# Sample attention of a decoder step, one batch row at a time: keys turned in place by VectorE, keys and values streamed in turn

## The chip, the cores and the metric

One core of a Trainium2 chip. The metric is the device time of one launch in microseconds. Engines are named as the profile names them: PE is TensorE (PEld its weight loads), DVE is VectorE, ACT is ScalarE, POOL is GpSimd, SP issues most of the loads. A "q" behind a name is that engine's instruction queue, where DMA issues and register work show.

## The reference

One layer of a hybrid decoder, for 256 prompt tokens and for 8 sample rows of 4 new tokens each, in float32. A half-weighted SwiGLU block, a mixing layer, a second half-weighted SwiGLU block, each behind an RMSNorm that is modulated by an adaLN product, and a last norm. The mixing layer has two groups of heads on the same normalised input: a gated delta rule (4 heads of 128, a causal convolution of width 4, one matrix state per head and row) and a block-sparse attention (8 heads of 64). For the sample rows the attention reads 2048 past keys and values from a paged cache:

```python
k_full = cache_k[page_table[:, : j * ppb]].reshape(b, j, MOBA_BLOCK, h, hd)
kmean = jnp.mean(k_full.astype(jnp.float32), axis=2)
gate = jnp.einsum("bqhd,bnhd->bqhn", q.astype(jnp.float32), kmean)
_, idx = lax.top_k(gate, n_sel)            # 3 of 8 blocks of 256 keys, per row, token and head
...
l_sel = selected_logits(q, k_sel, t, idx, slopes)
return attend_merged(l_sel, v_sel, l_own, v_own)   # one softmax over the chosen blocks and the new tokens
```

A page is 128 keys of 8 x 64 numbers, 256 KB; each of the 8 rows has 16 key pages and 16 value pages, 64 MB in all. The kernel computes all 2048 logits of a row, gets a block's gate from the sum of its logits, and masks the blocks that aren't chosen.

## The kernel before, in words

The program has one instruction stream per engine, written out by hand; what an engine does next is the order of its lines, and semaphores tie the streams together. The stages on the core are: adaLN and the first SwiGLU block (to about 290 us), the norm and the input projection (to 404), attention and delta rule (404 to 670), output projection (to 702), the second SwiGLU block.

Attention and delta rule are two loops.

The key loop (L1062, 64 steps of TensorE) takes the rows in two groups of four, and the keys of a group block by block. A step transposes eight 128 x 128 pieces of key pages (L704) into two PSUM banks; ScalarE copies the one (L1454) and VectorE the other (L1844) to SBUF; `logits` (L997) multiplies with the queries of four rows side by side, 32 columns of the array each. On every third step of four a piece of the prompt's own attention is woven in: `attention` (L967) on TensorE, `biased` (L1763) and `normalise` (L1754) on VectorE, exponentials on ScalarE. `block_logits` (L1779) takes maxima and sums, `selection` (L1789) ranks the eight blocks of a group's four rows at once with 12 operations, `probabilities` (L1436) makes the exponentials.

The delta rule (533 to 670 us) solves a triangular system in seven levels for nine (head, chunk) problems: each level is products on TensorE (L1177, L1186, L1190) and their evacuation on VectorE (L1922, L1960, L1974, L1975). Between the levels stand calls of `values(n)` (L1020): TensorE transposes probabilities and multiplies them with value pages (L1045). The four states of 1 MB each come in by loads on ScalarE's queue (L1504).

Pages are loaded one by one, half of them by SP and half by GpSimd: `page` (L531) reads the page number from a table into a register (L533) and issues one DMA of 128 partitions x 2 KB (L534). The keys have slots for three blocks, the values a ring; `stream_rest` (L552) waits for the transposes (`s_kt`) or the value products (`s_PV`) that free a slot. All keys go ahead of all values. The output weights and the second block's tiles follow on SP.

`copied(step)` is the wait for the evacuation of a delta rule step, one semaphore (`s_ge`) counted in the order of the steps. `released` is the wait for a weight slot of the projection before.

## Time and profile before

| | us |
|---|---|
| median of 3 runs | 934.43 (931.87 to 934.54) |
| the profiled execution | 935.48 |
| its span in the trace | 933.8 |
| PE busy | 857.8 |
| DVE busy | 501.7 |
| ACT busy | 304.7 |
| POOL busy | 114.2 |

The span is the time from the first to the last event that the profiler recorded; the 1.7 us beside it lie around it. Busy time of an engine is the sum over its instructions; an engine can be busy 92% of the span and still not be what the end waits for in a given stage, so the stages are looked at one by one. The granted clock is what the chip allowed TensorE in a stretch, as a share of its full 2.4 GHz; 0.50 is 1.2 GHz.

### The profile page before, as it was taken

What the parts mean: (1) busy time and instruction counts of PE and PEld (TensorE: products, weight loads), DVE (VectorE), ACT (ScalarE), POOL (GpSimd) and SP (SyncE); (2) the same over time, 40 slices, a digit from 0 to 9 for tenths busy, and PEclk for the clock granted to TensorE, in tenths of its full rate; (3) what the DMA queues carried; (4) which work ended last, traced back from release to release, by engine and by line L of the source; (5) the groups of instructions that cost most, each with busy time, mean ns of one, the idle gap of its engine ahead of it and who ended that gap; (6) DMA issues with size and microseconds to landing.
All of it is one profiled execution on the core that took longest, in us unless ns stands there. A gap on an engine that the chain in (4) does not pass through costs nothing.

```text
span 933.8 us, 19596 instructions
## 1 busy us (share of the span) xinstructions
PE 857.8 (92%) x7432; PEld 751.2 (80%) x7432; DVE 501.7 (54%) x961; ACT 304.7 (33%) x499; POOL 114.2 (12%) x197
## 2 busy tenths in 40 slices
PE   4799999999997999989999848898897999999996
PEld 3589999998997999966656524565776999999996
DVE  1454444544356667567656666658446655555363
ACT  1333232332324335553433611000224334333231
POOL 2000000000021000032212222230130000000021
PEclk9899999999999999999999998999998999999998
DMA  9979878785855251467768698898391554444401
GB/s 321 370 260 384 282 267 302 255 319 212 301 185 181 91 181 45 138 238 255 241 226 273 206 363 282 306 330 316 86 339 38 181 180 157 144 152 157 158 1 51
DMA packets 122163, 204.83 MB, mean 219 GB/s; under 512 B 7548, under 2 KB 56982, under 8 KB 121970
## 3 DMA queue, kind: packets, MB, share of 16 engines
q1 hardware_dynamic: 104976, 163.08, 50.6%
q0 software_dynamic: 11648, 38.45, 12.1%
q10 hardware_dynamic: 5474, 2.39, 1.0%
q8 instruction: 46, 0.75, 0.3%
q14 instruction: 19, 0.16, 0.0%
HBM read 199.01 MB, written 4.88 MB: 218 GB/s over the span
## 4 chain that ended last, share of the span: by engine, by line
PE 83%; DVE 5%; DMA 3%; issue 2%; ACTq 2%; ACT 2%; POOL 1%; POOLq 1%; DVEq 0%; SPq 0%
PE bank L741 19%; PE bank L743 18%; PE bank L742 18%; PE bank L704 9%; PE bank L723 4%; PE bank L1005 3%; PE bank L1241 3%; DMA kv<-in_cache_v 2%; ACTq L1504 2%; PE bank L1045 1%; DMA wring<-in_w_ada 1%; DVE wring_rounded L1579 1%; PE bank L1190 1%; POOLq L533 1%; PE bank L1186 1%
## 5 line engine op out<-in xcount | busy, mean ns | idle before, releaser
L741 PE MATMUL bank<-hn_rounded,kv_rounded 128*128 128x288 f32 x928 | 279.8, 301 | 16.2 <-DVE xs_rounded L1619 8.1
L742 PE MATMUL bank<-xs_rounded,kv_rounded 128*128 128x288 f32 x928 | 277.1, 299 | 0.0
L743 PE MATMUL bank<-hn_rounded,wring_rounded 128*128 128x288 f32 x928 | 276.2, 298 | 0.0
L1579 DVE TENSOR_TENSOR wring_rounded<-wring,kv_rounded 128x1024 fp32r<-128x1024 f32 (+1 forms) x164 | 188.3, 1198 | 71.4 <-ACT kv_rounded L1300 71.3
L1300 ACT CAST kv_rounded<-wring 128x1024 fp32r<-128x1024 f32 (+1 forms) x164 | 158.5, 1025 | 165.4 <-PE bank L743 112.4
L741 PEld LDWEIGHTS bank<-hn_rounded,kv_rounded 128*128 128x128 f32 x928 | 177.4, 191 | 19.5 <-issue 10.7
L743 PEld LDWEIGHTS bank<-hn_rounded,wring_rounded 128*128 128x128 f32 x928 | 178.0, 192 | 0.0
L742 PEld LDWEIGHTS bank<-xs_rounded,kv_rounded 128*128 128x128 f32 x928 | 177.8, 192 | 0.0
L741 PE MATMUL bank<-region_rounded,kv_rounded 128*128 128x288 f32 x352 | 104.8, 298 | 1.6 <-DVE modT L1571 1.6
L742 PE MATMUL bank<-region_rounded,kv_rounded 128*128 128x288 f32 x352 | 103.8, 295 | 0.0
L743 PE MATMUL bank<-region_rounded,wring_rounded 128*128 128x288 f32 x352 | 103.5, 294 | 0.0
L1633 DVE TENSOR_TENSOR sgate<-sgate,bank 128x288 f32<-128x288 f32 x44 | 20.0, 454 | 133.4 <-PE bank L743 121.8
L741 PEld LDWEIGHTS bank<-region_rounded,kv_rounded 128*128 128x128 f32 x352 | 65.9, 187 | 2.5 <-DVE modT L1571 2.0
L1844 DVE COPY wring<-bank 128x512 f32<-128x512 f32 x64 | 44.1, 689 | 43.3 <-PE bank L704 42.3
L743 PEld LDWEIGHTS bank<-region_rounded,wring_rounded 128*128 128x128 f32 x352 | 66.3, 188 | 0.0
L742 PEld LDWEIGHTS bank<-region_rounded,kv_rounded 128*128 128x128 f32 x352 | 66.1, 188 | 0.0
L1454 ACT COPY wring<-bank 128x512 f32<-128x512 f32 x64 | 37.3, 584 | 71.9 <-PE bank L704 71.9
L1267 ACT ACTIVATE sgate<-bank 128x288 f32<-128x288 f32 x44 | 18.1, 412 | 106.4 <-PE bank L743 106.4
L704 PEld LDWEIGHTS bank<-const,kv 128*128 128x128 f32 x352 | 38.2, 142 | 17.7 <-ACT wring L1454 12.4
L704 PE MATMUL bank<-const,kv 128*128 128x128 f32 x352 | 48.4, 281 | 0.0
L641 POOL TENSOR_TENSOR xs<-h 128x288 f32<-128x288 f32 x21 | 14.0, 668 | 257.5 <-DVE h L1657 257.1
L534 POOL DMA_DIRECT2D kv<-in_cache_v x64 | 34.4, 537 | 84.7 <-issue 50.7
(269 smaller groups left out, 973.0 us busy)
## 6 DMA issues: line engine op xcount, KB each, us to landing
wring<-in_ffn_up SPq DMA_DIRECT2D x44, 1024.0 KB, 7.7
wring<-in_w_ada SPq DMA_DIRECT2D x36, 1024.0 KB, 10.9
wring<-in_ffn_down SPq DMA_DIRECT2D x16, 1024.0 KB, 7.3
kv<-in_cache_v SPq DMA_DIRECT2D x64, 256.0 KB, 5.0
kv<-in_cache_v POOLq DMA_DIRECT2D x64, 256.0 KB, 5.1
wring<-in_w_in SPq DMA_DIRECT2D x14, 1024.0 KB, 6.4
kv<-in_cache_k SPq DMA_DIRECT2D x44, 256.0 KB, 4.5
kv<-in_cache_k POOLq DMA_DIRECT2D x44, 256.0 KB, 4.7
```

Of the source, the lines that this page charges most:

```text
L534: eng.dma_start(dst, cache[which][bass.ds(p, 1), :, :].rearrange("a p n -> (a p) n")).then_inc(landed, 16)
L704: return nc.tensor.transpose(out, in_, ident[0:n, 0:n])
L723: m = nc.tensor.matmul(out[32 * g:32 * g + 32, 0:P], cT[:, k, :], wring[:, slot, k, g * P:(g + 1) * P], start=(k == 0), stop=(k == KD - 1) ...
L741: nc.tensor.matmul(out, hi, rhs_hi, start=start, stop=False)
L742: nc.tensor.matmul(out, hi, rhs_lo, start=False, stop=False)
L743: return nc.tensor.matmul(out, lo, rhs_hi, start=False, stop=stop)
L1005: ins = mm(ps[4][32 * b4:32 * b4 + 32, 0:BLK], Qbd[:, c, 4 * (n // NBLK) + b4, :], ktb[:, c % 2, b4 // 2, (b4 % 2) * BLK:(b4 % 2 + 1) * BL ...
L1241: m = mm(ps[4 * (1 - g) + i][:, 0:TOK], wo[g][:, k, i * P:(i + 1) * P], mix[:, k, :], start=(k == 4), stop=(k == 3))
L1300: nc.scalar.copy(whiR[:, u % 2, c, :], wring[:, n % RING, c, :]).then_inc(s_whi, 1)
L1454: nc.scalar.copy(ktb[:, m % 2, 0, :], ps[2 * (m % 2)][:, :]).then_inc(s_ktA, 1)
L1579: v.tensor_tensor(wringR[:, slot, c, :], wring[:, slot, c, :], whiR[:, u % 2, c, :], ALU.subtract).then_inc(s_wlo, 1)
L1844: v.tensor_copy(ktb[:, m % 2, 1, :], ps[2 * (m % 2) + 1][:, :]).then_inc(s_ktD, 1)
```

## The change

The sample attention goes row by row. The work is cut in 61 turns (`portion`): for each row "A" for either half of its keys, "T", and "D" for each of its four value quads; the first row's gate and exponentials are turns of their own ("G", "E"). `turns(point)` says which turns stand at which of 34 points in the program; every engine calls `attend(point)` at the same points and does its part of these turns. Points 0 to 9 lie in a loop of the prompt's attention alone, 10 to 32 in the delta rule with 1.5 turns each, and the turns left over (43 to 60) stand after it, ahead of the output projection.

A quad is four pages, 1 MB. SP issues all of them, in the order k0 k1 v0 k2 v1 ... v7, into a ring of six slots and four more slots at the start; `load_quad` reads four page numbers at once. A value page goes to 128 partitions as before; a key page goes to 32 partitions, 8 KB in each. `keys_turned` has VectorE transpose a key quad of 128 x 2048 in place, in blocks of 32 x 32 (four per row, 32 in all); the 512 transposes on TensorE and the 128 copies are gone. `logits(b, half)` is 16 products of 256 columns with weights that GpSimd spreads from the queries (`query_weights`). ScalarE copies the logits out with sums, two small products make the gates, `selection(b)` ranks one row on VectorE, ScalarE makes five exponentials, TensorE transposes them, and `values(b, q)` multiplies 16 times 128 columns.

Beside that: evacuations of 19 delta rule steps go from VectorE to ScalarE (`BY_ACT`; the semaphore is split in two); the masks of the levels and of the decay, the q product and some small products go from VectorE to GpSimd; the products `spare_products(4)` are issued after the second and the third norm's sums, and eight of 256 columns ahead of the first SwiGLU block, and nothing reads their results. The state loads stay on ScalarE's queue. The output weights wait for the value products of row 7, the second block's tiles for the delta rule and the last row.

The diff, cut (indentation shortened):

```diff
-KU = 12
-PHASE = NB * NBLK
+NQ = PAST // PAGE // 4
+QRING = 6
...
+stream = [("k", 0), ("k", 1)]
+for b in range(NB):
+    stream += [("v", b), ("k", b + 2)] if b + 2 < NB else [("v", b)]
+place = {(kind, b, q): 4 * i + q for i, (kind, b) in enumerate(stream) for q in range(4)}
+def quad_slot(n):
+    return QRING + n if n < 4 else (n - 4) % QRING
+def quad(n, count=1):
+    slot = quad_slot(n)
+    if slot < 4:
+        return kvf[:, 2048 * slot:2048 * (slot + count)]
...
+def turns(point):
+    cuts = (0, 2, 3, 3, 4, 4, 5, 6, 7, 8, 9)
+    def upto(i):
+        return cuts[i] if i <= 10 else 9 + 3 * (i - 10) // 2
+    return range(upto(point), upto(point + 1))
...
+POINTS = 34
+LAST = 4 + 7 * NB + 1
+def portion(k):
+    if k < 4:
+        return (("A", 0, 0), ("A", 0, 1), ("G", 0), ("E", 0))[k]
+    b, r = divmod(k - 4, 7)
+    if r == 0:
+        return "T", b
+    if r < 3:
+        return "A", b + 1, r - 1
+    return "D", b, r - 3
...
+BY_ACT = {("row", 0), ("row", 1), ("row", 2), ("kt", 0), ("kt", 1), ("kt", 2), ("W", 2), ("us",), ("os",), ("W", 1),
+          ("U0",), ("S1",), ("V1",), ("o0",), ("o1",), ("rms", 0), ("rms", 1), ("rms", 2), ("rms", 3)}
...
-    p = eng.value_load(ptab[0:1, bass.ds(table, 1)], min_val=0, max_val=NPHYS - 1)
-    eng.dma_start(dst, cache[which][bass.ds(p, 1), :, :].rearrange("a p n -> (a p) n")).then_inc(landed, 16)
-def k_step(eng, y, k, table):
-    for x in range(4):
-        page(eng, table + 2 * x + y, k_unit(k % 3, x)[:, y, :], 0, s_kv[y][4 * (k % 3) + x])
...
+    def load_quad(n):
+        (kind, b), q = stream[n // 4], n % 4
+        _, pages = nc.values_load_multi_w_load_instructions(ptab[0:1, 16 * b + 4 * q:16 * b + 4 * q + 4], engines=[mybir.EngineType.SP],
+                                                            min_val=0, max_val=NPHYS - 1)
+        for pi in (0, 2, 1, 3):
+            rows = cache[kind == "v"][bass.ds(pages[pi], 1), :, :]
+            if kind == "k":
+                dst, src = quad(n)[32 * pi:32 * pi + 32, :].rearrange("p (t n) -> p t n", t=4), rows.rearrange("a (t l) n -> l (a t) n", t=4)
+            else:
+                dst, src = page_rows(b, q, pi), rows.rearrange("a p n -> (a p) n")
+            sp.dma_start(dst, src).then_inc(s_qd[quad_slot(n)], 16)
+    for n in range(4 * len(stream)):
+        if n in (0, 2):
+            sp.wait_ge(*released(("in", 3 + n // 2)))
+        elif n in (4, 6):
+            sp.wait_ge(*released(("in", 3 + n // 2)))
+        elif n == 8:
+            sp.wait_ge(s_cg, 1)
+            sp.wait_ge(s_csil, CC)
+        elif n >= 10:
+            (kind, b), q = stream[(n - QRING) // 4], (n - QRING) % 4
+            if kind == "k":
+                sp.wait_ge(s_lg, 2 * b + q // 2 + 1)
+            else:
+                sp.wait_ge(s_PV, 4 * b + q + 1)
+        load_quad(n)
+    for g in range(2):
+        sp.wait_ge(s_PV, 28 + 2 * g)
         for k in range(2):
             sp.dma_start(wo[g][:, 4 * k:4 * k + 4, :], wout[:, 4 * k:4 * k + 4, 512 * g:512 * g + 512]).then_inc(s_wo[g], 16)
...
+    def query_weights(b):
+        if b >= 2:
+            pool.wait_ge(s_lg, 2 * b - 2)
+        elif b == 0:
+            pool.wait_ge(s_qz, 2)
+        for hh in range(2):
+            out = W[b % 2][:, hh, :, :].rearrange("p f (x i t) -> p f x i t", x=4, i=2)[:, :, :, hh, :]
+            ins = nc.gpsimd.tensor_tensor(out, Q4[:, hh, :, b, :].unsqueeze(2).to_broadcast([P, 8, 4, NT]),
+                                          cst("pim").unsqueeze(1).unsqueeze(3).to_broadcast([P, 8, 4, NT]), ALU.mult)
+        ins.then_inc(s_W, 1)
...
+    def spare_products(n):
+        for _ in range(n):
+            mm(ps[6][:, :], ones, const[:, lay["lev"][0]:lay["lev"][0] + 512], start=True, stop=True)
...
+    def logits(b, half):
+        pe.wait_ge(s_X, 4 * b + 2 * half + 2)
+        if half == 0:
+            pe.wait_ge(s_W, b + 1)
+            if b:
+                pe.wait_ge(s_PTe, b)
+        for j in range(4):
+            for c in range(4):
+                m = mm(ps[5][32 * c:32 * c + 32, BLK * half:BLK * half + BLK], W[b % 2][:, j // 2, 2 * c + j % 2, :],
+                       keys(b, half)[:, :, :, 4 * c + j, :], start=(j == 0), stop=(j == 3), tile_position=(0, 32 * c))
+        m.then_inc(s_lg, 1)
...
+    def values(b, q):
+        pe.wait_ge(*quad_landed(place[("v", b, q)]))
+        if q == 0:
+            pe.wait_ge(s_PTe, b + 1)
+            if b:
+                pe.wait_ge(s_om, b)
+            else:
+                pe.wait_ge(s_zero, 1)
+        for pi in range(4):
+            for c in range(4):
+                m = mm(ps[7][32 * c:32 * c + 8, 0:P], PT[:, q, 32 * c + 8 * pi:32 * c + 8 * pi + 8],
+                       page_rows(b, q, pi)[:, c * P:(c + 1) * P], start=(q == 0 and pi == 0), stop=False, tile_position=(0, 32 * c))
+        m.then_inc(s_PV, 1)
...
-    for m in range(4 * 2 * NBLK):
-        n, c = m // 4, m % 4
-        for pair in range(2):
-            pe.wait_ge((s_ktA, s_ktD)[pair], m + 1)
-            for x in range(2):
-                if c == 0:
-                    for y in range(2):
-                        pe.wait_ge(s_kv[y][4 * (n % 3) + 2 * pair + x], 16 * (n // 3 + 1))
-                for y in range(2):
-                    ins = T(ps[2 * (c % 2) + pair][:, x * BLK + y * PAGE:x * BLK + (y + 1) * PAGE],
-                            k_unit(n, 2 * pair + x)[:, y, c * P:(c + 1) * P], P)
-            ins.then_inc(s_kt, 1)
-        if c == 2:
...
+    def attend_turn(k):
+        what, b = portion(k)[0:2]
+        if what == "A" and b < NB:
+            logits(b, portion(k)[2])
+        elif what == "G":
+            gates(b)
+        elif what == "T":
+            if b:
+                m = gathered(b - 1)
+            if b < NB:
+                transposed(b)
+            else:
+                m.then_inc(s_c6, 1)
+        elif what == "D":
+            values(b, portion(k)[2])
+            if portion(k)[2] == 0 and b + 1 < NB:
+                gates(b + 1)
+    def attend(point):
+        for k in turns(point):
+            attend_turn(k)
+    for s in range(HM + 2):
+        attention(s)
+        if s < 8:
+            qk_sum(s)
+        attend(s)
...
+    def logits_out(b):
+        act.wait_ge(s_lg, 2 * b + 2)
+        for q in range(NQ):
+            ins = fn(LP[b % 2][:, q, :], ps[5][:, q * P:(q + 1) * P], ACT.Copy, accum_out=gts[:, q:q + 1])
+        ins.then_inc(s_ev, 1)
+    def exponentials(b):
+        act.wait_ge(s_sel, b + 1)
+        for q in range(NQ):
+            fn(LP[b % 2][:, q, :], LP[b % 2][:, q, :], ACT.Exp, bias=nb[:, q:q + 1], accum_out=rsum[:, q:q + 1])
+        fn(pown, sown[:, b, :], ACT.Exp, bias=mbT[:, 0:1], accum_out=rsum[:, NQ:NQ + 1]).then_inc(s_pe, 1)
...
-        v.tensor_copy(ktb[:, m % 2, 1, :], ps[2 * (m % 2) + 1][:, :]).then_inc(s_ktD, 1)
...
+    def keys_turned(b, half):
+        for q in (2 * half, 2 * half + 1):
+            n = place[("k", b, q)]
+            dve.wait_ge(*quad_landed(n))
+            v.transpose(quad(n), quad(n)).then_inc(s_X, 1)
+    def selection(b):
+        dve.wait_ge(s_G, b + 1)
+        L = LP[b % 2]
+        v.tensor_copy(Gs, ps[6][:, 0:8]).then_inc(s_gs, 1)
+        v.tensor_tensor(L.rearrange("p q n -> p (q n)"), L.rearrange("p q n -> p (q n)"), cst("biasQ"), ALU.add)
+        dve.wait_ge(s_gs, b + 1)
+        other = Gs.unsqueeze(1).to_broadcast([P, NQ, 8])
+        mine = Gs[:, 0:NQ].unsqueeze(2).to_broadcast([P, NQ, 8])
+        v.tensor_tensor(cmpA, other, mine, ALU.is_gt)
+        own(v.tensor_tensor(cmpB, other, mine, ALU.is_equal))
+        own(v.tensor_tensor(cmpB, cmpB, cst("earl").rearrange("p (q n) -> p q n", q=NQ), ALU.mult))
...
+    def level_mask(l):
+        for x in range(3 if l < 2 else 2):
+            pr = probs(x)
+            g.tensor_tensor(NTl[:, pr[0]:pr[-1] + 1, :], AN[:, pr[0]:pr[-1] + 1, 1, :],
+                            lev[:, l, :].unsqueeze(1).to_broadcast([P, len(pr), P]), ALU.mult).then_inc(s_ntl, 1)
+    pool.wait_ge(*copied(("gram", 4)))
```

## Rows read from the trace of the kernel before

**Rows 1.** Windows by stage: stretch, length, busy us of each engine, granted clock, DMA, GB/s.
```profile
404.00:533.00 129.00, 125.62 (x1180) 80.10 (x1174) 80.37 (x183) 58.61 (x126) 31.99 (x60) 0.99 0.71 238
533.00:670.00 137.00, 109.98 (x939) 71.91 (x935) 86.47 (x204) 13.42 (x37) 34.11 (x63) 0.95 0.81 283
670.00:702.00 32.00, 31.28 (x128) 24.24 (x128) 14.28 (x29) 8.78 (x8) 12.35 (x16) 1.00 1.04 321
```

**Rows 2.** TensorE's timeline, both ends of the stage: start, length, line, tiles, idle before.
```profile
403.64 1.49 PE L962 MATMUL bank<-region,adasb 128*32 128x32 f32 x64 [1.90 <-DVE wring L1748]
...
670.53 1.69 PE L1241 MATMUL bank<-hn,kv 128*128 128x288 f32 x6 [0.60 <-issue]
```

**Rows 3.** Lines by form, 404 to 533: count, busy us, mean ns, idle before.
```profile
L704 PE MATMUL bank<-const,kv 128*128 128x128 f32 x352 | 48.4, 281 | 0.0
L1844 DVE COPY wring<-bank 128x512 f32<-128x512 f32 x64 | 44.1, 689 | 43.3 <-PE bank L704 42.3
```

**Rows 4.** Lines by form, 533 to 670.
```profile
L1045 PE MATMUL bank<-kv,const 128*32 128x512 f32 x256 | 35.0, 647 | 9.0 <-DMA kv<-in_cache_v 7.5 <-issue 1.3
...
L704 PE MATMUL bank<-const,sgate 128*128 128x128 f32 x30 | 6.1, 286 | 10.1 <-ACT sgate L1267 10.1
```

**Rows 5.** VectorE's timeline: bias and last maximum of one head.
```profile
409.53 0.55 DVE L1769 SCALAR_TENSOR_TENSOR wring<-const,bank 128x384 f32<-128x384 f32 x1 [0.16 <-PE bank L974]
...
410.32 0.41 DVE L1773 TENSOR_REDUCE wring<-wring 128x1 f32<-128x256 f32 x1
```

**Rows 6.** ScalarE's timeline: the longer exponential of a head.
```profile
412.99 0.49 ACT L1267 ACTIVATE wring<-wring 128x256 f32<-128x256 f32 x1
```

**Rows 7.** VectorE's timeline: the longest operation of normalising a head.
```profile
423.15 0.35 DVE L1761 TENSOR_SCALAR wring<-wring 128x256 f32<-128x256 f32 x1
```

**Rows 8.** GpSimd's timeline: one product of 288 columns.
```profile
290.59 0.67 POOL L641 TENSOR_TENSOR xs<-h 128x288 f32<-128x288 f32 x1 [20.59 <-DVE h L1657]
```

**Rows 9.** VectorE's timeline: one product of 1152 columns.
```profile
542.59 1.35 DVE L1885 TENSOR_TENSOR wring<-region 128x1152 f32<-128x1152 f32 x1
```

**Rows 10.** VectorE's timeline: the selection's first, seventh and last operation, and a copy.
```profile
473.31 0.23 DVE L1796 TENSOR_TENSOR region<-region 128x64 f32<-128x64 f32 x1
...
474.69 0.17 DVE L1802 TENSOR_TENSOR region<-region 128x8 f32<-128x8 f32 x1
...
475.25 0.22 DVE L1807 TENSOR_SCALAR region<-region 128x8 f32<-128x8 f32 x1
475.38 0.68 DVE L1844 COPY wring<-bank 128x512 f32<-128x512 f32 x1
```

**Rows 11.** TensorE's timeline: logits of four rows and the transposes behind them.
```profile
409.43 0.64 PE L1005 MATMUL bank<-wring,adasb 128*32 128x256 f32 x8
410.00 1.09 PE L704 MATMUL bank<-const,kv 128*128 128x128 f32 x8
```

**Rows 12.** ScalarE's queue: the issues of the state loads.
```profile
546.69 11.44 ACTq L1504 DMA_DIRECT2D region<-in_state_gdn  x3
558.15 4.04 ACTq L1504 DMA_DIRECT2D const<-in_state_gdn  x1
```

**Rows 13.** TensorE's timeline: its stop before the last head's products.
```profile
476.78 0.55 PE L704 MATMUL bank<-const,wring 128*128 128x128 f32 x3 [2.15 <-DVE wring L1761]
```

**Rows 14.** Windows of single stretches: granted clock, DMA share and GB/s at the end.
```profile
477.00:481.00 4.00, 4.00 (x22) 2.31 (x21) 0.32 (x1) 0.16 (x1) 0.00 (x0) 0.57 0.42 165
596.00:601.00 5.00, 4.97 (x28) 2.17 (x29) 2.58 (x3) 0.00 (x0) 0.54 (x1) 0.66 0.32 116
300.00:308.00 8.00, 7.45 (x35) 7.48 (x36) 7.68 (x17) 6.04 (x10) 0.00 (x0) 0.58 0.11 40
11.20:12.20 1.00, 0.00 (x0) 0.00 (x0) 0.00 (x0) 0.00 (x0) 0.00 (x0) 1.00 1.00 236
584.00:594.00 10.00, 9.07 (x79) 6.34 (x78) 5.53 (x11) 0.60 (x2) 4.18 (x8) 1.00 1.03 389
```

**Rows 15.** SP's timeline: four page issues.
```profile
384.13 3.61 SPq L534 DMA_DIRECT2D kv<-in_cache_k  x4
```

**Rows 16.** Instructions of line 533 (page number loads): ns shortest, median, longest.
```profile
L533 SPq TENSOR_LOAD <-ptab x128: 262/270/463, 367.5 to 632.8; - x128
```

More of the change, by code:

```diff
@@ L662, in _ @@
+            for point in range(29, POINTS):
+                attend(point)
             pool.wait_ge(*copied(("S2",)))
@@ L878, in _ @@
             ada_T(3, 1)
+            for _ in range(4):
+                mm(ps[3][:, 0:256], ones, const[:, 0:256], start=True, stop=True)
+                mm(ps[3][:, 256:512], ones, const[:, 0:256], start=True, stop=True)
             first_up_tile(0, number[("up", 0, 0)] % RING, 0)
@@ L1130, in _ @@
                 m.then_inc(s_gp, 1)
-            values(5)
+            attend(14)
             def w_rows(g):
@@ L1474, in _, with attend @@
+            def attend(point):
+                for k in turns(point):
+                    attend_turn(k)
+            act.wait_ge(s_csil, CC)
+            for s in range(HM + 2):
+                if s < 8:
+                    fn((RSq if s < 4 else RSk)[:, s % 4, :], Cv[:, s, :], ACT.Square).then_inc(s_qks, 1)
                 if 1 <= s <= HM:
@@ L1511, in _ @@
             fn(sqg[:, HG:8, :], sqg[:, HG:8, :], ACT.Exp, scale=-0.5).then_inc(s_gr, 1)
+            for k in range(turns(33)[0], LAST):
+                attend_turn(k)
             round_quarters(S1ST, range(4))
```

816 lines of the change are left out of this document (397 added, 419 removed).

## Prediction

> **What bounds the kernel now.** I read the windows by stage first. The change works between the end of the input projection and the start of the output projection: the key loop, 404 to 533 us, and the delta rule with the values woven in, 533 to 670 us [rows 1]. In the key loop TensorE is busy 125.6 of 129 us while VectorE has 80 and the DMA share is 0.71; in the delta rule TensorE has 110 of 137 and VectorE 86. So TensorE sets the pace of the first half, and a chain of dependent steps that passes between TensorE and VectorE that of the second; neither is set by the stream. TensorE's timeline gives the bounds: first product of the stage at 403.64, output projection from 670.53, that is 266.9 us [rows 2]. The lines by form say what fills the first half: 352 plain transposes of key pages are 48.4 us alone, and the copies of their results hold VectorE for 44.1 us [rows 3]. In the second half the values' products are 35.0 us, and TensorE is idle 10.1 us ahead of L704's transposes, for ScalarE, and 7.5 us ahead of the values, for pages to land [rows 4].
>
> **What goes.** All 512 key transposes on TensorE and the 128 copies go. That looks like a gain of a third of the stage, but the transposes aren't dropped: VectorE does them in place, and in its own order they stand right where TensorE needs their result. So I don't subtract busy time; I build the new stage as one chain and then take off what can overlap.
>
> **The prompt's heads** used to lie inside the key loop and are now a loop of their own. One head passes VectorE's bias and two maxima (409.53 to 410.73, 1.2 us [rows 5]), two exponentials with their sums on ScalarE (the longer is 0.49 [rows 6]; 1.0 together), and three operations of normalising (the longest is 0.35 [rows 7]; 0.8): 3.0 us. Eight heads and 3 us of lead make 27.
>
> **The delta rule's own chain** is 137 less the 35.0 of values, the 6.1 of transposes that belong to the old probabilities, the 10.1 and the 7.5 [rows 1, 4]: 78.3, call it 79. Masks and the q product move to GpSimd. There 288 columns took 0.67 us, 2.3 ns a column [rows 8], where VectorE took 1.35 for 1152, 1.2 ns [rows 9]. The causal mask costs 1.3 more, each of seven levels 0.5 to 0.7 more where it isn't hidden: 6. The evacuations that move to ScalarE I cost at nothing: ScalarE is busy 13.4 of 137 [rows 1]; without that cover they would cost what they cost on VectorE. Together 85.
>
> **One batch row.** No 2048-column transpose stands in the trace. The nearest rows are the 1152-column product, 1.35 us, and the 64-column one of the selection, 0.23 [rows 9, 10]: 1.03 ns a column gives 2.28 us, and the copies' 44.1/64 = 0.69 us for 512 columns give the same slope [rows 3]. Without the fixed part it is 2.1; at GpSimd's 2.3 ns a column, the slowest elementwise row, 4.7. I take 2.28, because these rows are of the same engine, and keep 2.1 to 3.3 (halfway up) for the range. Then:
> - four transposes, 9.1 us;
> - logits: four products of 256 columns side by side take 0.57 us (409.43 to 410.00, eight records for four products [rows 11]); 8 such groups, 4.6;
> - selection: the old one, 12 operations for four rows, ran from 473.31 to about 475.4, 0.17 us each; the new one has 17 small ones and two of 512 columns at 0.68 [rows 10], 4.3 us for one row. Half of it lies beside the values of the row before: 2.2;
> - the logits' four copies with sums on ScalarE and the gate products, half hidden: 4 x 0.49 [rows 6] + 0.4, halved, 1.2;
> - values: 32 groups took 35.0 [rows 4], 1.09 each; four, 4.4;
> - transposed probabilities, sums and gathering: 1.5.
>
> That is 23.0 a row, and 184 for eight. The bounds of the transposes alone move it from 178 to 217.
>
> **What overlaps.** The second half's transposes run beside the first half's logits where both turns fall on one point, in about four rows: 9. The prompt's exponentials beside the first turns: 6. The delta rule's gated norm beside the turns left over after it: 6. Together -21 (0 to -60: the upper end is all of the transposes but the first).
>
> **ScalarE's queue.** The state loads hold it for 11.44 + 4.04 us [rows 12], which is what TensorE waited 10.1 us for. They stay there, and now evacuations, copies of logits and exponentials stand behind them. I put back 5 (0 to 10).
>
> **The clock.** After TensorE had been idle 2.15 us at 476.78 [rows 13] the granted clock was 0.57 of full from 477 to 481, and 0.66 from 596 to 601 after a similar stop [rows 14]: below 1.00 means 1.2 instead of 2.4 GHz for part of the stretch, and 4 x 0.43 = 5 x 0.34 = 1.7 us lost. TensorE now waits some 4.5 us for each pair of transposes, 12 times if eight first halves and four second halves stand bare; with the follow-up in the next turn 1.8 each: +22 (0 to 45).
>
> The Trainium skill, page "SBUF — State Buffer", section "Who interferes with whom", says that VectorE and GpSimd share a port pair under an exclusive lock, which speaks against putting masks on GpSimd beside VectorE's transposes. No row here shows such a stop apart, and the sum has none.
>
> **Spare products.** After each of two norms, and ahead of FFN0, ones-products are issued to keep the clock. 300 to 308 us runs at 0.58 [rows 14], up to 8 x 0.42 = 3.4 us at each of three places if the clock held. Four products of 512 columns are 4 x 0.43 = 1.7 us (128 of 288 columns took 31.28 [rows 1]) inside a gap of some 4 us, so a gap longer than the 2.15 us above may remain: -3 (0 to -8).
>
> **Sum.** 27 + 85 + 184 - 21 + 5 + 22 = 302 against 266.9: +35. The profiled execution took 935.5 (span 933.8); 935.5 + 35 - 3 = 967.5. The median of the runs shown lies 1.0 below it: 966.
>
> **Loads.** SP now issues all 64 quads of 1 MB. Before, four page issues took 3.61 us from the first to the end of the last, 1.09 from start to start by the starts that the row groups [rows 15], of which 0.27 is a load of the page number [rows 16]. One load for four pages makes 4 x 1.09 - 3 x 0.27 = 3.5 us a quad. Quads from the tenth on also wait for a quad to be consumed. What stood behind the pages on SP (output weights, FFN1's tiles) stands behind all 64 now, which costs nothing while the chain is longer than the stream.
>
> **Rival A, faster: the engines overlap and the stream sets the pace.** Quad 10 can go when row 1's first keys are used, near 403.6 + 27 + 17 = 448. 54 quads x 3.5 = 189 bring it to 637; 2.7 for the last MB to land and 5.4 for two MB of output weights at 389 GB/s [rows 14], 645: -25. With the spare products and the median, 906. For it: TensorE alone would need at most 181 us of the stage, 125.6 + 110.0 less 48.4 and 6.1 [rows 1, 3, 4]. Against it: VectorE would have 80 + 86 - 44 + 73 + 34 = 230 us of work in 242 [rows 1, 3], less what is moved to ScalarE and GpSimd, in program order behind waits. It decides once a row's chain and its share of the delta rule fall under 28 us.
>
> **Rival B, slower for another reason: key pages land at half the rate.** They now go to 32 partitions instead of 128. If that halves 389 GB/s, a key quad lasts 5.4 us: 24 x 5.4 + 30 x 3.5 = 235 from 448, 683, and 8 to the end, 691: +20, so 952. The nearest row is 236 GB/s at a full DMA share at 11.2 to 12.2 us, while a load to 32 partitions is among what runs [rows 14]; by it a quad lasts 4.4 us and the stage ends near 667. It decides from about 230 GB/s down.
>
> The Trainium skill, page "SBUF — State Buffer", section "Door 1: The DMA port swizzle", says that partitions 0 to 31 cover 8 of 16 ports, and gives 189 GB/s for them. By that a key quad would last 5.5 us and the time would be 954; the pages of a quad go to four such groups, and no row shows whether they run side by side.
>
> **Rival C, no change: the change does what it says and the clock holds.** Without the 22 and the 11 that ScalarE's queue and the slower steps add, the chain is 269: 934. For it: 584 to 594, with 0.9 us of idle time in short pieces, ran at 1.00 [rows 14]. Against it: the stops would be longer.
>
> **How the numbers follow.** Forecast 0.45, A 0.33, B 0.10, C 0.12. The forecast's own range is 945 to 1000 (no loss of clock at one end; transposes at 3.3 us, or the clock at its worst, at the other). 8 in 10 reaches to A: 903 to 1000. About 0.3% is what a measurement of this kernel can tell from no change; C splits evenly around it (0.06 same, 0.03 either side): faster 0.36, same 0.06, slower 0.58.
>
> **What would show it.** Transposes of 2.3 us on VectorE and TensorE's idle time before the logits ended by them: the chain is right. A granted clock near 0.8 in the stage: the clock's term is right; 0.97 or more: C or A. SP never waiting for a quad's release, and TensorE waiting for landings: A or B, told apart by the GB/s in stretches of keys. ScalarE's first evacuation after the state loads late by some 10 us: that term. A full clock after 300 us: the spare products work. The prediction is wrong if transposes of the next row run while TensorE works on this row's values and the delta rule, so that the 73 us on VectorE lie beside TensorE's 181 rather than ahead of them.

## The result

The changed kernel took 981.08 us, median of 4 runs (976.78 to 985.09), against 934.41 before: a ratio of 1.051 (95% interval 1.048 to 1.0539). The forecast was 966, slower, from a range of 903 to 1000. The profiled execution took 976.78 us, the fastest of the four, with a span of 974.9, 41.1 more than the span before.

TensorE's timeline gives the same two ends of the stage as [rows 2]: first product and start of the output projection.

```profile
400.90 0.75 PE L1080 MATMUL bank<-region,spare 128*32 128x32 f32 x64 [3.17 <-issue]
...
711.70 1.78 PE L1368 MATMUL bank<-hn,kv 128*128 128x288 f32 x3 [1.93 <-DMA kv<-in_w_out]
```

So the stage lasts 310.8 us instead of 266.9: +43.9. It starts 2.7 earlier, and from the output projection to the end there are 263.2 us, as before (263.3). All of the loss of this execution is in the stage. The windows of the changed kernel: the whole stage, a half of logits that ran at the low clock, one that ran at the full clock, and the start of the input projection (columns as in [rows 1]).

```profile
401.00:712.00 311.00, 208.79 (x2497) 144.98 (x2497) 176.13 (x372) 64.74 (x250) 42.53 (x45) 0.80 0.76 221
523.00:528.00 5.00, 3.64 (x32) 1.38 (x32) 5.00 (x3) 0.00 (x0) 0.00 (x0) 0.50 0.02 9
642.00:645.00 3.00, 1.93 (x32) 0.94 (x32) 3.00 (x3) 0.00 (x0) 0.00 (x0) 1.00 1.05 321
300.00:308.00 8.00, 8.00 (x63) 8.00 (x62) 7.67 (x14) 5.31 (x7) 0.00 (x0) 1.00 0.01 2
```

Beside [rows 1]: TensorE was busy 236 of 266 us, and is now 209 of 311. VectorE has 176, 9 more than before (167). No engine is full, the DMA share is 0.76 as before, and the granted clock has fallen from 0.97 to 0.80. The last row answers to the one of 300 to 308 in [rows 14]: 1.00 instead of 0.58.

The lines by form say where TensorE stood: 44.5 + 19.8 us ahead of the logits, for VectorE's transposes, and another 5.3 for row 0 in a form not shown.

```profile
L1963 DVE STREAM_TRANSPOSE kv<-kv 128x2048 f32<-128x2048 f32 x20 | 45.1, 2281 | 7.1 <-DMA kv<-in_cache_k 7.1
L1127 PE MATMUL bank<-kv,adasb 128*32 128x256 f32 x320 | 34.4, 606 | 44.5 <-DVE kv L1963 44.5
...
L1127 PE MATMUL bank<-region,adasb 128*32 128x256 f32 x128 | 12.9, 571 | 19.8 <-DVE region L1963 19.8
```

### The profile page after: what moved, and what is told of

Same layout as the page of the kernel before. It is cut to its first block, busy times and chain, and to the rows that moved or that the text cites. A ratio compares the mean times of both kernels' runs of the same rounds, so it can differ in the third digit from the quotient of the medians.

```text
span 974.9 us, 19785 instructions
## 1 busy us (share of the span) xinstructions
PE 836.6 (86%) x7870; PEld 745.2 (76%) x7870; DVE 507.7 (52%) x946; ACT 295.9 (30%) x587; POOL 83.5 (9%) x110
## 4 chain that ended last, share of the span: by engine, by line
PE 47%; DVE 13%; SPq 4%; issue 2%; ACT 1%; DMA 1%; POOL 0%; DVEq 0%; ACTq 0%
PE bank L842 11%; PE bank L844 10%; PE bank L843 10%; PE bank L1127 4%; PE bank L1368 3%; DVE kv L1963 3%; SPq L649 3%; DVE region L1963 2%; SPq L641 1%; PE bank L805 1%; PE bank L1168 1%; DMA kv<-in_w_out 1%; DVE wring L1963 1%; PE bank L1307 1%; PE bank L1311 1%
## 5 line engine op out<-in xcount | busy, mean ns | idle before, releaser
L842 PE MATMUL bank<-hn_rounded,kv_rounded 128*128 128x288 f32 x928 | 276.6, 298 | 6.1 <-DVE wring_rounded L1761 4.3
L842 PEld LDWEIGHTS bank<-hn_rounded,kv_rounded 128*128 128x128 f32 x928 | 174.5, 188 | 10.4 <-DVE wring_rounded L1761 4.9
L843 PEld LDWEIGHTS bank<-xs_rounded,kv_rounded 128*128 128x128 f32 x928 | 174.8, 188 | 0.0
L1127 PE MATMUL bank<-kv,adasb 128*32 128x256 f32 x320 | 34.4, 606 | 44.5 <-DVE kv L1963 44.5
L1127 PEld LDWEIGHTS bank<-kv,adasb 128*32 128x32 f32 x320 | 13.7, 165 | 61.6 <-DVE kv L1963 48.3
L1963 DVE STREAM_TRANSPOSE kv<-kv 128x2048 f32<-128x2048 f32 x20 | 45.1, 2281 | 7.1 <-DMA kv<-in_cache_k 7.1
L824 PE MATMUL bank<-wring,cT 128*32 128x128 f32 x1152 | 36.7, 282 | 7.2 <-DMA wring<-in_w_ada 7.2
L702 POOL TENSOR_TENSOR xs<-h 128x288 f32<-128x288 f32 x21 | 14.0, 666 | 310.8 <-DVE h L1839 310.4
L824 PEld LDWEIGHTS bank<-wring,cT 128*32 128x32 f32 x1152 | 31.9, 113 | 10.1 <-issue 10.0
```

The lines of the kernel that those rows point to most:

```text
L824: m = nc.tensor.matmul(out[32 * g:32 * g + 32, 0:P], cT[:, k, :], wring[:, slot, k, g * P:(g + 1) * P], start=(k == 0), stop=(k == KD - 1) ...
L842: nc.tensor.matmul(out, hi, rhs_hi, start=start, stop=False)
L843: nc.tensor.matmul(out, hi, rhs_lo, start=False, stop=False)
L1127: m = mm(ps[5][32 * c:32 * c + 32, BLK * half:BLK * half + BLK], W[b % 2][:, j // 2, 2 * c + j % 2, :], keys(b, half)[:, :, :, 4 * c + j, ...
L1963: v.transpose(quad(n), quad(n)).then_inc(s_X, 1)
```

## The experiments

Stage means the time between the two ends above, in the profiled execution. All ratios are to the kernel before, timed on the same chip; its median was 934.4 to 935.1 on the chips used, so that rows can be compared with each other to about 1 us beside their own spread. e1_short leaves the keys unturned and e5_k128 and e11_k128 lay them out wrongly, so these three compute something else; all others do the whole computation.

| run | what differs | median us | ratio (95%) | stage us |
|---|---|---|---|---|
| before | | 934.4 | 1 | 266.9 |
| the change | | 981.1 | 1.051 (1.048 to 1.054) | 310.8 |
| e1_short | transposes of 32 columns | 930.6 | 0.996 (0.992 to 0.999) | 266.6 |
| e2_fill | 16 products per wait | 988.3 | 1.057 (1.053 to 1.060) | 328.2 |
| e2b_fill8 | 8 products per wait | 977.4 | 1.046 (1.041 to 1.051) | 308.9 |
| e3_early | first halves turned four turns earlier, second halves one | 969.5 | 1.037 (1.033 to 1.040) | 301.5 |
| e3b_early_d3 | first halves turned two turns earlier, second halves one | 947.5 | 1.014 (1.009 to 1.018) | 277.7 |
| e4_nospare | no spare products | 993.1 | 1.060 (1.053 to 1.066) | 322.1 |
| e5_k128 | key pages on 128 partitions | 979.6 | 1.046 (1.042 to 1.050) | 313.6 |
| e8_before_spare | before, with spare products | 930.1 | 0.994 (0.991 to 0.997) | 267.6 |
| e10a | e3b, row 1 sooner | 942.0 | 1.008 (1.005 to 1.010) | 274.9 |
| e10b | e10a, more turns sooner | 930.9 | 0.995 (0.992 to 0.997) | 263.6 |
| e11_k128 | e10b, keys on 128 partitions | 924.6 | 0.988 (0.983 to 0.992) | 257.0 |
| e12_two_more | e10b, two quads sooner | 926.8 | 0.991 (0.988 to 0.994) | 261.4 |

### The price of the transposes: e1_short

```diff
-v.transpose(quad(n), quad(n)).then_inc(s_X, 1)
+v.transpose(quad(n)[:, 0:32], quad(n)[:, 0:32]).then_inc(s_X, 1)
```

> Leaves out most of the key transposes: each of the 32 turns only the first 32 of its 2048 columns (0.2 us instead of 2.28), with all waits as they are. Theory: the transposes stand on the path between the landing of a key half and its logits, and the stops they make cost clock as well. In the changed kernel's trace the logits waited 70 us for VectorE in all, and the logits' groups ran at half the clock behind these stops; so the stage should lose some 50 us of waits and 15 to 25 of slow products, until the loads catch up: 905 to 930 us, TensorE's clock above 0.9 in the stage. Rival (the loads with their ring of six quads set the pace of the whole stage): the same waits reappear as waits for key pages, 965 to 981 us.

930.6 us, 50 less than the changed kernel, at the slow end of the theory's range. Its lines by form:

```profile
L1127 PE MATMUL bank<-kv,adasb 128*32 128x256 f32 x320 | 25.2, 469 | 25.2 <-DVE kv L1963 25.2
...
L1963 DVE STREAM_TRANSPOSE kv<-kv 128x32 f32<-128x32 f32 x20 | 3.4, 194 | 28.1 <-DMA kv<-in_cache_k 28.1
```

The transposes are 0.19 us each, yet VectorE still stands 28 us ahead of them, now for key pages to land. Removing the whole work brought the stage to 266.6 us, the length it had before the change. So the transposes, with the stops that they make, cost 44 us in the stage of the profiled executions and 50 in the medians; and right behind them lies a second limit, the loads, which is why it isn't more. One part of the expectation failed: the granted clock of the stage is 0.82, not above 0.9.

### The clock behind the stops: e2_fill and e2b_fill8

```diff
+for _ in range(16 if half == 0 else 2 if b in (0, 3, 6) else 16):
+    mm(ps[5][:, BLK * half:BLK * half + BLK], ones, const[:, 0:256], start=True, stop=True)
 pe.wait_ge(s_X, 4 * b + 2 * half + 2)
```

> Ones-products of 256 columns that nobody reads are issued on TensorE ahead of each wait for a key half (16 of them, 3.5 us at the full clock; 2 where both halves stand on one point). The waits stay. Theory (clock term, forecast at 22 us): logits go from 3.6 to 1.9 us and the granted clock of the stage from 0.80 to above 0.9, so 955 to 966 us. Rival (the low clock lies beside other waits and costs nothing): 978 to 984 us; and if the products lie on the path instead of in the stops, slower than 984.

Slower, 988.3 us (the profiled execution, with the 328.2 of the table, was the slowest of five, 997.1). A row of TensorE's timeline shows why: 16 products (32 records) took 7.07 us, 0.44 each, where the stops are 4.5 long on average; the logits behind them do run at the full clock, in 1.9 us.

```profile
499.60 7.07 PE L1125 MATMUL bank<-const 128*128 128x256 f32 x32
506.60 1.94 PE L1129 MATMUL bank<-region,adasb 128*32 128x256 f32 x32
```

e2b_fill8 has 8 products, and 1 where the halves share a point.

> As e2_fill with half as many: 8 products ahead of each half's wait, 1 where both halves stand on one point. In e2_fill 16 of them took 7.07 us (0.44 each, not the 0.22 that was counted on), so they outlasted the stops of 4.5 us by some 2.5 each and put 30 to 40 us on the path. Eight take 3.5 and fit into a stop. Theory (low clock behind the stops costs some 20 us): logits at 1.9 us, granted clock of the stage above 0.87, 960 to 972 us. Rival (what the clock gives back is taken by the wait for key and value pages, since the loads stand behind the ring): 976 to 985 us, with more waits for DMA.

977.4 us: inside the rival's range, and 4 less than the changed kernel, which its runs (974.3 to 987.3) can't tell from no change. Its lines by form:

```profile
L1125 PE MATMUL bank<-const 128*128 128x256 f32 x214 | 51.2, 392 | 0.6 <-ACT spare L1584 0.6
...
L1129 PE MATMUL bank<-kv,adasb 128*32 128x256 f32 x320 | 22.4, 428 | 19.7 <-DVE kv L1965 19.7
```

The logits from these slots fell from 34.4 us to 22.4 (with the other two forms: 52.9 to 35.2), and the clock of the stage rose from 0.80 to 0.88. Of these 18 us about 2 arrived in the stage. Two things stand against them in its trace. The 107 products are 51 us of TensorE, and on the chain of work that ended last three groups of them stand with 3.45, 4.47 and 3.46 us, ahead of logits whose keys were turned before the group ended. And ScalarE's issues of the state loads, which the changed kernel's chain doesn't hold, stand on this one with 8.9 us (459.0 to 468.0). The run can't part what either costs in the end. What it shows: the clock's 18 us at the logits can't be bought back with products that have to fit into stops of uneven length.

### The order of VectorE's work: e3_early and e3b_early_d3

```diff
-if what == "A" and b < NB:
-    keys_turned(b, portion(k)[2])
+if k == 0:
+    keys_turned(0, 0)
+elif what == "A" and portion(k)[2] == 0 and b < NB:
+    keys_turned(b, 1)
...
+elif what == "E":
+    keys_turned(1, 0)
...
+elif what == "D" and portion(k)[2] == 1 and b + 2 < NB:    # e3_early
+    keys_turned(b + 2, 0)
...
 elif what == "D" and portion(k)[2] == 3:
     weighted(b)
+    if b + 2 < NB:                                         # e3b_early_d3, in place of the above
+        keys_turned(b + 2, 0)
```

> VectorE turns a row's first key half three turns earlier in its order (behind the selection of the row before) and the second half where the first stood; nothing else changes. Theory (the order of VectorE's stream puts the transposes ahead of the logits; they could lie beside the values and the delta rule): seven first halves lose a stop of some 4.5 us and part of the second halves' too, with clock coming back: 940 to 958 us. Rival (the key pages land no earlier, so VectorE waits for the DMA there and holds up the delta rule's evacuations behind it): 975 to 990 us.

(By the list of turns it is four turns, not three.) 969.5 us: 12 less than the changed kernel, outside of both expectations. The waits show both mechanisms at once (us in all, times, longest):

```profile
PE bank L1145 <- DVE spare L2008: 28.6, 6, 14.4
...
DVE kv L1963 <- DMA kv<-in_cache_k: 26.0, 9, 8.9
...
DVE region L1963 <- DMA region<-in_cache_k: 10.5, 4, 4.3
```

TensorE's stops ahead of the logits went from 69.6 us to some 15. But VectorE waited 36.5 us for key pages at the new place, and the weighting of a row stood behind that wait in VectorE's order, so that TensorE stood 28.6 us ahead of the gathering.

> As e3_early, but the first half is turned behind the last value quad of two rows before (after the weighting) rather than behind its second quad. In e3_early VectorE waited 36 us for key pages and the gathering waited 29 us for a weighting behind them. Theory (the loads land too late for an early turn, and VectorE's order carries that wait to others): less of both, 955 to 968 us. Rival (the wait for pages is the same wherever the turn stands): 967 to 975 us.

947.5 us, beyond the theory's end. Two turns later in VectorE's order the pages have mostly landed:

```profile
PE bank L1127 <- DVE kv L1963: 20.3, 4, 9.7
...
DVE kv L1963 <- DMA kv<-in_cache_k: 7.9, 3, 7.1
...
PE bank L1145 <- DVE spare L2008: 7.1, 5, 4.9
```

VectorE's work is the same in all three kernels (174 to 177 us in the stage). Two places for the same instructions in one engine's order gave 12 and 34 us.

### The stream's start: e10a and e10b

In e3b_early_d3 SP, which issues all pages, is what runs almost without a pause:

```profile
400.64 6.52 SPq L649 DMA_DIRECT2D region<-in_cache_v  x8
451.60 5.70 SPq L649 DMA_DIRECT2D kv<-in_cache_v  x8
...
668.95 4.69 SPq L669 DMA_DIRECT2D kv<-in_w_out  x4
```

It stands idle from 407 to 451.6 us, because quad 10 waits for row 1's first logits, and then issues 54 quads in 217 us.

```diff
-cuts = (0, 2, 3, 3, 4, 4, 5, 6, 7, 8, 9)
+cuts = (0, 2, 3, 4, 5, 7, 8, 9, 9, 9, 9)        # e10a
+cuts = (0, 2, 3, 4, 5, 7, 8, 9, 10, 11, 12)     # e10b
...
-return cuts[i] if i <= 10 else 9 + 3 * (i - 10) // 2
+return cuts[i] if i <= 10 else 12 + 7 * (i - 10) // 4      # e10b
```

> As e3b_early_d3, with the first turns placed earlier in the prompt's loop: row 0's gate, exponentials and transposed probabilities at points 1 to 3 and both halves of row 1 at point 4, instead of points 6 and 7; from point 10 on all is as before. In e3b_early_d3 SP stood idle from 407 to 451 us, since the tenth quad waits for row 1's first logits, and then issued 54 quads in 217 us, 4.0 each, almost without a pause. Theory (by now the stream with its ring is the pace, and it starts late): the stream starts some 15 us earlier and the output projection 10 to 15 earlier, 932 to 940 us. Rival (the row chain is the pace; earlier loads just wait in the ring): 945 to 950 us.

941.96 us, 5.5 less than e3b_early_d3: the right direction, but outside both ranges and half the size of the theory.

> As e10a, and the turns also go on through points 7 to 9 (twelve done by point 10 instead of nine) and at 1.75 a point in the delta rule, so that 9 turns instead of 18 are left behind it. Theory (stream sets the pace, the consumers stand ready earlier): 922 to 935 us, more waits for pages inside the delta rule and fewer after it. Rival (the turns wait for pages inside the delta rule and hold up its steps, in the order of each engine): 940 to 955 us.

930.9 us, inside the theory's bounds, and 50 less than the changed kernel: as much as leaving the transposes out, but with the whole computation. Against the kernel before it gains nothing of its own yet: that kernel with the spare products alone takes 930.1 (e8_before_spare below). SP's timeline and two windows (a long one, and one in which only key pages land):

```profile
399.76 7.93 SPq L649 DMA_DIRECT2D region<-in_cache_v  x8
442.60 6.19 SPq L649 DMA_DIRECT2D kv<-in_cache_v  x8
...
653.92 4.64 SPq L669 DMA_DIRECT2D kv<-in_w_out  x4
```

```profile
440.00:650.00 210.00, 167.19 (x2215) 127.54 (x2207) 145.06 (x312) 50.98 (x199) 39.09 (x39) 0.89 1.02 279
516.00:527.00 11.00, 7.80 (x129) 6.32 (x127) 8.21 (x26) 1.96 (x10) 2.44 (x4) 0.84 1.07 243
```

54 quads take 211 us from 442.6, and the DMA share is 1.02 from 440 to 650. The end is set by the stream: TensorE's last long stop is for a value quad.

```profile
656.67 1.89 PE L1168 MATMUL bank<-region,spare 128*8 128x128 f32 x32 [7.53 <-DMA region<-in_cache_v]
```

### Where key pages land: e5_k128 and e11_k128

```diff
-dst, src = quad(n)[32 * pi:32 * pi + 32, :].rearrange("p (t n) -> p t n", t=4), rows.rearrange("a (t l) n -> l (a t) n", t=4)
+dst, src = quad(n)[:, 512 * pi:512 * pi + 512], rows.rearrange("a p n -> (a p) n")
```

> Key pages are landed on 128 partitions of 2 KB, as value pages are, instead of 32 partitions of 8 KB; the rest is unchanged, so the logits are of wrongly laid out keys. In the changed kernel a key quad took 4.0 us of SP's time in the last stretch where loads set the pace, a value quad 3.1 to 3.4, at 230 to 260 GB/s and 350. Theory (landing on 32 partitions is slower, but decides only in the last stretch and where a half is awaited): 4 to 10 us faster, 971 to 977. Rival (it paces the stage): 950 to 965. No effect: 979 to 983.

979.6 us, 1.5 less than the changed kernel: no effect that its runs can tell. The landing isn't its pace.

> e10b with key pages landed on 128 partitions of 2 KB instead of 32 of 8 KB (logits of wrongly laid out keys, as in e5_k128). In e10b SP issued 54 quads from 442.6 to 653.9 us, 3.9 each, at a DMA share above 1 and 250 to 300 GB/s, and VectorE waited only 7 us for key pages, so the stream is the pace there, which it wasn't in the changed kernel. Theory (rival B of the forecast: 32 partitions land slower; 24 key quads at 4.1 instead of some 3.4): 910 to 922 us. Rival (the pace is SP's issue and the ring, not the landing): 926 to 933 us.

924.6 us, between the two expectations: 6.2 less than e10b. The same two windows as for e10b:

```profile
440.00:650.00 210.00, 165.05 (x2223) 126.18 (x2226) 149.13 (x313) 51.79 (x201) 39.11 (x39) 0.89 0.88 287
517.00:528.00 11.00, 10.38 (x103) 9.46 (x103) 8.39 (x15) 1.30 (x6) 2.50 (x2) 0.84 0.88 282
```

With only key pages landing, e10b moved 243 GB/s at a DMA share of 1.07: the DMA engines were full at 62% of the 389 GB/s that [rows 14] show for other loads. On 128 partitions the rate is 282 GB/s at a share of 0.88: the engines are no longer full, and SP's issue, 16 pages in 13.6 us around either window, is the limit. The mechanism of rival B is there, but it is worth 6 us, because SP stands close behind it. The Trainium skill, page "SBUF — State Buffer", section "Door 1: The DMA port swizzle", gives 189 GB/s for a load to the first 32 partitions; here four such loads, to four groups of partitions, shared the time and reached 243 together, and for this pattern the measured number decides. No run here loads one group alone.

### Spare products: e4_nospare and e8_before_spare

e4_nospare takes the products without a reader out of the changed kernel (both `spare_products(4)` and the eight ahead of the first SwiGLU block); e8_before_spare puts the same into the kernel before:

```diff
 sumsq(1)
+pe.wait_ge(s_cst2, 16)
+spare_products(4)
...
 sumsq(2)
+spare_products(4)
```

> Undoes one part: no products without a reader (neither the four after the second and the third norm's sums nor the eight ahead of the first SwiGLU block). Theory (they keep the clock over the gaps): the first stretch of the input projection falls back from 1.00 to about 0.58 and the stage starts some 2.7 us later; with the third norm 3 to 7 us slower in all, 983 to 988 us. Rival (no effect beside what the stage's start shows): 979 to 983 us.

993.1 us, 12 more than the changed kernel and 5 beyond the expectation. The two profiled executions lie further apart, 18.6 (995.4 against 976.8), and only these can be taken apart: the start of the stage is 4.4 us later, the part from the output projection on 2.9 longer, and the other 11.3 are in the stage, where no instruction differs. Of the 4.4, 2.0 were there when TensorE began the second norm's sums (295.00 instead of 292.98 us), a place where the runs with spare products spread from 292.2 to 295.7; so only the 2.4 from there to the stage are those products' own. A stretch of the prompt's loop, the same 70 products in both kernels, shows at least part of the 11.3 (first e4_nospare, with the window at 300 us ahead of it, then the changed kernel):

```profile
300.00:308.00 8.00, 7.63 (x40) 7.66 (x41) 7.67 (x16) 6.28 (x9) 0.00 (x0) 0.66 0.06 24
426.00:455.00 29.00, 25.91 (x70) 14.46 (x70) 14.98 (x41) 12.94 (x46) 0.00 (x0) 0.50 0.00 1
```

```profile
421.00:443.00 22.00, 16.02 (x70) 9.22 (x70) 14.74 (x40) 13.03 (x46) 0.00 (x0) 0.89 0.00 1
```

29 us at a clock of 0.50 against 22 at 0.89. Runs of the changed kernel itself span 8 us, and those of e4_nospare 12. So e4 shows 2.4 + 2.9 = 5.3 us for the products at the two norms, and none for the eight ahead of the first SwiGLU block; 7 of the rest is a clock that stayed low once it was low, and that isn't an effect of the edit that a run here has shown.

> The kernel before with one part of the change alone: the ones-products after the second and the third norm's sums and ahead of the first SwiGLU block. Taking them out of the changed kernel moved the start of the stage by 4.4 us and the time from the output projection to the end by 2.9. Theory (they keep the clock): 926 to 930 us, clock 1.00 instead of 0.58 at 300 to 308 us and after the third norm. Rival (there, the gaps are filled by other work and they delay the first tile): 933 to 937 us.

930.1 us, 4.5 less than before (0.994, 0.991 to 0.997). In the profiled executions, 5.3 apart, 2.7 lie between the second norm's sums and the stage and 2.1 behind the stage, close to e4's 2.4 and 2.9. The window at 300 us, and the third norm's gap on TensorE:

```profile
300.00:308.00 8.00, 8.00 (x62) 8.00 (x62) 7.67 (x15) 6.15 (x9) 0.00 (x0) 1.00 0.01 2
```

```profile
700.61 3.60 PE L794 MATMUL bank<-const 128*128 128x512 f32 x8
704.80 0.37 PE L741 MATMUL bank<-hn_rounded,kv_rounded 128*128 128x288 f32 x1 [0.60 <-DVE xs_rounded L1630]
```

Four products (eight records) take 3.60 us and leave 0.60 idle. In the kernel before, the same place on TensorE's timeline:

```profile
707.97 0.58 PE L741 MATMUL bank<-hn_rounded,kv_rounded 128*128 128x288 f32 x1 [4.03 <-DVE xs_rounded L1619]
```

There the gap is 4.03 us of idle time, and the first product takes 0.58 instead of 0.37.

### Two value quads sooner: e12_two_more

Quads 10 and 11 go into two slots that only row 0's keys use in the change:

```diff
-return QRING + n if n < 4 else (n - 4) % QRING
+return QRING + n if n < 4 else n - 4 if n in (10, 11) else (n - 4) % QRING
...
+elif n == 10:
+    sp.wait_ge(s_lg, 1)
+elif n >= 12 and n not in (16, 17):
...
+act.wait_ge(s_PV, 4)     # ahead of the first delta rule tiles that lie in these slots, on VectorE too
```

> e10b with value quads 2 and 3 of row 0 landed in the two extra slots that row 0's keys leave, so that they wait for row 0's first logits (about 412 us) instead of row 1's (442); the ring and all other waits are as they are. Theory (the stream is the pace from its start): the third row's keys come 4 to 7 us earlier and so does the end, 923 to 928 us. Rival (the next wait of the ring takes it up: the quads behind still wait for row 1's second logits): 929 to 932 us.

926.8 us (0.991, 0.988 to 0.994), the lowest median with the whole computation, 8 us under the kernel before and inside the theory's range. But its runs (923.6 to 930.9) overlap with those of e10b (928.4 to 931.6) and of the kernel before with spare products (928.0 to 933.8): the 4 us to the one and the 3 to the other aren't clear of noise. The stage is 2.2 us shorter than in e10b.

```profile
414.95 5.69 SPq L649 DMA_DIRECT2D wring<-in_cache_v  x8
446.20 5.23 SPq L649 DMA_DIRECT2D kv<-in_cache_k  x8
```

The two quads go at 415 instead of 442.6, but the next still waits for row 1's logits, until 446.2; so of 27 us a few are left.

## The forecast, step by step

**What bounds the kernel before, and which way it goes.** Right. The gain on TensorE (it is busy 27 us less in the stage) did not reach the end, because the transposes came to stand on VectorE right ahead of their use. e1_short gives their price in place as 44 to 50 us. The forecast's median is 15 us too low: 9 of them lie in the stage, and most of the others in that the profiled execution was 4.3 below the median, where the forecast took its own to lie 1.0 above.

**The durations.** The transpose was put at 2.28 us, from a product of 1152 columns and a copy of 512; it measured 2.281. A row's selection was put at 4.3; VectorE ran one from 655.12 to 659.40. A value quad, put at 1.09, took 1.06 at the full clock. A half of logits, put at 2.3, took 1.93 at the full clock and 3.64 at the low one (the windows at 642 and 523 us above). The prompt's heads (27) and the delta rule's chain (85) weren't measured apart from the turns woven into them. The stop between VectorE and GpSimd for which the sum had nothing isn't in the trace: all 32 transposes took 2.26 to 2.31 us, also those from 555.15 us beside two of GpSimd's masks (554.30 to 556.79), which took their usual 1.25 each.

**The clock.** The mean of 0.80 in the stage is what the forecast named as its sign, and the logits alone ran 18 us longer than in e2b_fill8. The term of 22 is thus of the right size as time of slow products. On the path the trace puts less: nine halves of logits on the chain that ended last took 31.6 us, where 9 x 1.93 are 17.4, so 14. That the time would fall by as much isn't shown: e2b_fill8 gave back 4 of the median, and e1_short and e10b had a clock of 0.82 and 0.83 in stages as short as before, with the stream as the pace. Rival C, a clock that holds, is out.

**ScalarE's queue, +5.** Nothing in this execution. The state loads' issues held ScalarE for 15.5 us in [rows 12], and for 6.1 now, and ScalarE then went on waiting for VectorE:

```profile
460.82 4.24 ACTq L1629 DMA_DIRECT2D region<-in_state_gdn  x3
465.09 1.85 ACTq L1629 DMA_DIRECT2D spare<-in_state_gdn  x1
467.07 0.22 ACT L1395 ACTIVATE region<-region 128x18 f32<-128x18 f32 x1 [5.64 <-DVE region L2056]
```

The mechanism is there in other runs: in e2b_fill8 the same issues took 9.4 us, and ScalarE's next operation stood 8.86 behind them with nothing else to wait for, on the chain that ended last.

**The stream, "which costs nothing while the chain is longer than the stream".** This is the step that failed: +35 forecast, +43.9 measured. The sentence takes the longer of two over the whole stage, but in this ring the one sets the pace first and then the other. SP waited 93.2 us for logits to free a slot, in 10 waits, the longest 41.2 for quad 10:

```profile
SPq L641 <- PE bank L1127: 93.2, 10, 41.2
```

So the stream falls behind with the chain, and where the chain gets shorter, behind the delta rule, 12 quads are still to be issued. The chain that ended last changes over just ahead of this place (from 638 us on, start and length, cut):

```profile
638.27 4.42 DVE region L1963 x2
...
642.73 1.98 PE bank L1127 x32
644.73 0.30 SPq L641
...
701.04 10.52 DMA kv<-in_w_out
```

Up to 644.7 us it runs through transposes, logits and the delta rule's steps, as forecast. From there to the landing of the output weights it is made of SP's page loads and these weights alone: 67 us in which the sum had the chain as the pace and no load. SP's timeline from there on (keys of row 7, then the values):

```profile
654.15 16.14 SPq L649 DMA_DIRECT2D kv<-in_cache_k  x16
671.85 6.18 SPq L649 DMA_DIRECT2D region<-in_cache_v  x8
679.59 13.47 SPq L649 DMA_DIRECT2D kv<-in_cache_v  x16
694.62 5.90 SPq L649 DMA_DIRECT2D region<-in_cache_v  x8
```

VectorE's transposes of row 7 and TensorE's values each wait for their quad:

```profile
669.75 2.31 DVE L1963 STREAM_TRANSPOSE kv<-kv 128x2048 f32<-128x2048 f32 x1 [3.67 <-DMA kv<-in_cache_k]
673.75 2.31 DVE L1963 STREAM_TRANSPOSE kv<-kv 128x2048 f32<-128x2048 f32 x1 [1.68 <-DMA kv<-in_cache_k]
677.84 2.31 DVE L1963 STREAM_TRANSPOSE kv<-kv 128x2048 f32<-128x2048 f32 x1 [1.79 <-DMA kv<-in_cache_k]
```

```profile
697.02 1.90 PE L1168 MATMUL bank<-kv,spare 128*8 128x128 f32 x32 [0.95 <-DMA kv<-in_cache_v]
700.63 1.89 PE L1168 MATMUL bank<-region,spare 128*8 128x128 f32 x32 [1.71 <-DMA region<-in_cache_v]
706.25 1.89 PE L1168 MATMUL bank<-region,spare 128*8 128x128 f32 x32 [3.73 <-DMA region<-in_cache_v]
```

With the 1.9 us for the output weights these are 7.1 + 7.1 + 1.9 = 16.1 us of waits for landings, where the sum had none (the idle time is in brackets; 0.76 of the values' 7.1 stands ahead of these rows). That is 7 more than the 8.9 that the sum lacked, so its other terms together were some 7 too high, ScalarE's 5 among them; the rest isn't parted. In e5_k128, where keys land on 128 partitions, the waits for keys are 3.4 and those for values 10.4, and the end is no earlier: the landing on 32 partitions isn't what it waits for.

**Spare products, -3 (0 to -8).** The stage starts 2.7 earlier, but 2.3 of that stood at the second norm's sums already, within the spread of the runs there; that it comes near 3 is luck. The products' own worth is 5.3 by e4_nospare and 4.5 by e8_before_spare. The forecast put four of them at 1.7 us because it divided 31.28 us by 128 records of [rows 1]; a product leaves two records, so four took 3.60, and fill the whole gap rather than half of it. It had counted two records for each product of the logits [rows 11] and forgot to here. The changed kernel shows little of this in sum: 0.4 between the second norm and the stage, for a reason that stays open, and 0.1 behind the stage, where the output projection now begins at the low clock behind the last stops (0.93 from 711.7 to 743 us, where [rows 1] have 1.00).

**The rivals.** A (overlap, 906) is what e3b and e10b made of the change by moving the transposes in VectorE's order and starting the stream sooner: 930.9, with the stream as the pace, as A said. Its time was too low by 25 us, for the most part because SP needed 3.9 us a quad and not 3.5, the waits for the ring among them (54 x 0.4 = 22). B's mechanism is real at 243 GB/s, near the row of 236 that the forecast took as the nearest, and worth 6 us once the stream sets the pace. The forecast's last sentence named the sign by which it would be wrong, transposes lying beside the values and the delta rule: with the given order they did not, and with another order they do.

## What to carry to other kernels

Work that moves from a full engine to one with room gains only if it also stands early enough in the new engine's order: here the 73 us of transposes cost 44 to 50 us right ahead of their use, and 50 came back when they stood two turns earlier and the loads began sooner. An early place is only as good as its data: four turns earlier, the wait for pages held up everything behind it. Where a ring ties loads to consumption, stream and chain don't hide each other; look at where the issuer waits and where the chain that ended last passes to it, and start the stream as soon as a slot can be found. And compare a change with the kernel before plus its small parts: the spare products alone brought the old order to 930.1, where the new order's best two versions, which have them too, stand at 930.9 and 926.8.

## What the runs showed of the hardware

- An in-place float32 transpose of 128 x 2048 in blocks of 32 x 32 took 2.28 us on VectorE, 1.11 ns a column, near the 1.17 of the elementwise product in [rows 9].
- Four key pages landing on 32 partitions each filled the DMA engines (share 1.07) at 243 GB/s; the same pages on 128 partitions moved at 282 at a share of 0.88.
- The same 70 products of the prompt's loop ran at a granted clock of 0.89 in the changed kernel's execution and at 0.50, 1.2 GHz, in that of e4_nospare. There it stayed at this level for all of the 29 us. Why it fell in the one and not in the other stays open.
- The same four state loads held ScalarE's queue for 5.3 us in e5_k128 and for 11.9 in e3b_early_d3; what makes the difference isn't shown.
